# All 128 dot products of the first picked tile in the first ten pairs of expert blocks, none in routing

### What does this kernel compute?

```python
def one(args):
    hb, eb, gb = args
    ub = jnp.take(u_tab, eb, axis=0)
    vb = jnp.take(v_tab, eb, axis=0)
    a = jax.nn.gelu(jnp.einsum('nd,nhkd->nhk', hb, ub), approximate=False)
    return jnp.einsum('nhk,nhkd->nd', gb * a, vb)
```

### What does the change do?

The number of slots done in routing goes from 32 to 0. The ten first pairs take all 128 slots of tile 0 instead of 96, by the same formula; every later pair has the slots it had. The wait in routing for the token row is left out with the dot products.

```diff
-DOTS_EARLY = 32
+DOTS_EARLY = 0
...
-                    if done == 0 and b == 0:
+                    if done == 0 and b == 0 and DOTS_EARLY:
                         dve.wait_ge(S.row_in, 16)
                     for slot in dots(done, b):
                         use(slot)
```

### What did one profiled run look like?

How to read it: one execution, slowest core, us unless ns; L and a number is a source line. 1 busy time by engine, 2 the same in 40 slices (tenths; PEclk the granted TensorE clock), 3 DMA queues, 4 the chain that set the end, 5 groups by cost and what they waited for, 6 DMA issues and landing times.

```text
span 3335.6 us, 43974 instructions
## 1 busy us (share of the span) xinstructions
PE 3045.6 (91%) x16658; PEld 2331.2 (70%) x16658; DVE 2407.0 (72%) x4987; ACT 935.2 (28%) x1271; POOL 1489.0 (45%) x1188
## 2 busy tenths in 40 slices
PE   8899978577888469999999999999999999999997
PEld 1466644245555369988888887888888888788886
DVE  1233324999988878887777777878777777778798
ACT  0111111138888622222222222222122222212222
POOL 0010000425554334346656565656565565666453
PEclk9999989889999879999999999999999999999999
DMA  9711131602222367789999999999999999999883
GB/s 357 212 64 63 57 145 64 208 7 108 108 108 108 151 223 264 265 292 353 366 351 366 359 350 368 353 370 353 355 351 369 349 360 344 352 347 336 307 295 140
DMA packets 305919, 858.73 MB, mean 257 GB/s; under 512 B 25376, under 2 KB 108832, under 8 KB 303984
## 3 DMA queue, kind: packets, MB, share of 16 engines
q0 software_dynamic: 151344, 551.09, 45.1%
q1 hardware_dynamic: 154333, 305.79, 25.6%
q10 hardware_dynamic: 108, 0.22, 0.0%
HBM read 793.86 MB, written 63.15 MB: 257 GB/s over the span
## 4 chain that ended last, share of the span: by engine, by line
PE 50%; DMA 5%; POOL 4%; DVE 3%; issue 2%; ACT 0%; DVEq 0%; SPq 0%; ACTq 0%
PE y_ps L1889 22%; PE a_ps L1870 20%; PE picked_ps L1907 5%; DMA shared<-in_peer_u,ids 3%; PE uT_ps L1857 3%; POOL shared L1453 2%; POOL quad L1464 1%; DMA shared<-in_peer_v,ids 1%; DVE uT_lo L1615 1%; DVE shared L1674 1%; DVE shared L1644 0%; DMA quad<-in_peer_v,idsT 0%; DVE shared L1657 0%; ACT uT_hi L1534 0%; DVE m_lo L1630 0%
## 5 line engine op out<-in xcount | busy, mean ns | idle before, releaser
L1453 POOL DMA_INDIRECT shared<-in_peer_u,ids x480 | 560.7, 1168 | 595.3 <-DVE acts L1657 507.1
L1657 DVE CUSTOM_DVE_ANT_0 shared<-shared 128x1024 f32<-128x1024 f32 x480 | 579.2, 1221 | 173.5 <-DMA shared<-in_peer_u,ids 172.9
L1870 PE MATMUL a_ps<-h_hi,uT_lo 128*128 128x320 f32 x2048 | 643.8, 314 | 1.7 <-DVE h_lo L1786 1.7
L1870 PE MATMUL a_ps<-h_hi,uT_hi 128*128 128x320 f32 x2048 | 633.8, 309 | 0.0
L1870 PE MATMUL a_ps<-h_lo,uT_hi 128*128 128x320 f32 x2048 | 633.8, 309 | 0.0
L1889 PE MATMUL y_ps<-v_hi,m_lo 128*128 128x512 f32 x1280 | 511.5, 400 | 25.7 <-DVE shared L1644 14.6
L1644 DVE TENSOR_TENSOR shared<-shared,y_ps 128x512 f32<-128x512 f32 x630 | 422.5, 685 | 150.2 <-PE y_ps L1889 149.5
L1889 PE MATMUL y_ps<-v_lo,m_hi 128*128 128x512 f32 x1280 | 504.6, 394 | 0.0
L1889 PE MATMUL y_ps<-v_hi,m_hi 128*128 128x512 f32 x1280 | 502.3, 392 | 0.0
L1464 POOL DMA_INDIRECT quad<-in_peer_v,idsT x384 | 443.9, 1156 | 120.1 <-issue 120.1
L1870 PEld LDWEIGHTS a_ps<-h_hi,uT_lo 128*128 128x128 f32 x2048 | 386.1, 189 | 7.2 <-issue 2.1
(11 more groups left out here) (187 smaller groups left out, 4197.2 us busy)
## 6 DMA issues: line engine op xcount, KB each, us to landing
shared<-in_peer_u SPq DMA_DIRECT2D x128, 512.0 KB, 7.5
v_all<-in_peer_v SPq DMA_DIRECT2D x128, 512.0 KB, 7.5
gate_blocks<-dense SPq DMA_DIRECT2D x10, 4096.0 KB, 12.1
gates<-gate_blocks SPq DMA_DIRECT2D x64, 640.0 KB, 22.1
w_ada<-in_w_ada SPq DMA_DIRECT2D x12, 2048.0 KB, 11.7
x_in<-in_x_prompt SPq DMA_DIRECT2D x16, 512.0 KB, 4.5
shared<-in_peer_u,ids POOLq DMA_INDIRECT x480, 8.7
shared<-in_w_in SPq DMA_DIRECT2D x8, 768.0 KB, 13.2
```

The costliest lines, as they stand in the source:

```text
L1453: pool.indirect_dma_start(out=rows[n % 4], out_offset=None, in_=u_table if n < DOTS else v_table, in_offset=bass.IndirectOffsetOnAxis(ap=i ...
L1657: nc.vector.tensor_tensor_reduce(out=rows[n % 4], in0=rows[n % 4], in1=token_row, scale=1.0, scalar=0.0, op0=ALU.mult, op1=ALU.add, accum_ ...
L1870: last = nc.tensor.matmul(a_ps[n][:, 0:GROUP], lhs[s][:, k, :], rhs[:, k, tok], start=k == 0 and m == 0, stop=k == KD - 1 and m == 2)
```

### What were the times without the change?

| | |
|---|---|
| time, median of 3 runs | 3333.01 us (3329.55 to 3342.83) |
| profiled execution: time, span | 3337.24 us, 3335.6 us |
| TensorE (PE) busy | 3045.6 us, 91% of the span |
| VectorE (DVE) busy | 2407.0 us, 72% |
| GpSimd (POOL) busy | 1489.0 us, 45% |
| dot products in experts, L1657 | x480, 579.2 us, mean 1221 ns |
| gathers for them, L1453 | x480, 560.7 us, mean 1168 ns |

### What was predicted before the run?

The prediction took the wait for the vector engine to bound routing's second period and the matrix engine the first ten pairs. 36 us off and 26 us back net about 10 us off 3333: 3324 us, range 3302 to 3346.

### Faster or slower?

Change in run time: +0.92%.

The changed kernel took 3368.82 us (median of 4 runs, 3360.32 to 3371.0) against 3337.18 us before (median of 4 runs): ratio 1.0092, 95% interval 1.0062 to 1.0121, so about 31 us slower. The profiled execution took 3360.32 us, the shortest of the four.

A forecast was written before the change was run, and what follows sets the result against it.

The forecast's parts named there:

- The gain in routing: Routing's second period: without the 32 dot products both engines are ready nearly together, taking 36 us off the path.
- The wait behind the batch: First ten pairs, eighth collecting addition: TensorE stalls about 3.1 us in a pair with 13 dot products, 0.6 with 12.
- The first pair: First of the ten pairs: counted like any pair with 12 dot products, a stall of 0.6 us.
- 26 us given back: First ten pairs: TensorE's stalls behind the batches, 8 x 3.1 + 2 x 0.6 = 26 us lost.
- The sum: Whole kernel: 36 us gained in routing, 26 us given back in the ten pairs, net about 10 us off 3333.
- The other side: Ten pairs: gathers land at 7.9 us in every batch, losing 51 us against 36, time near 3348; slower had chance 0.14.

### Why was the prediction wrong?

The forecast was 3324 us, about 10 us faster, with a chance of 0.14 for a slower kernel; the kernel became 31 us slower.

**Main cause.** The moved dot products have to get their rows through a ring of four buffers. With 13 of them in a pair, five stand in a row ahead of one collecting addition, the last three wait (0.4 to 1.4 us each in one of these pairs) for gathers that could not be issued earlier, the addition comes late, and TensorE, which limits this stage, stands still until its PSUM bank is free. The first ten pairs grew from 295.3 to 354.4 us, 40.5 us of it more waiting of TensorE and 18.6 us the longer time that the same TensorE work took at a lower clock. With eight row buffers and everything else in its place they took 306.7 us, VectorE waited for no gather, and the kernel took 3316.63 us against 3335.13 before.

**The gain in routing: right direction, too large, and its reason half right.** I took 36 us off for 32 dot products that cost 1.14 us each, because I read all of them as standing inside TensorE's wait of 35.97 us. Only 18 of them started in that wait, 14 earlier in the same period. They count all the same, because VectorE sets the length of the period: it idled 0.9 of 77.3 us before, and after the change TensorE still waits 7.87 us for it, so the two engines are not ready nearly together, which is what I had forecast they would be. Routing's second period shortened by 32.2 us. The dot products had partly filled gaps that VectorE has anyway: its idle time in the period rose from 0.9 to 3.9 us, 2.0 of that a new wait for ScalarE's copy of the keys, and its busy time fell by 35.3, not 36.5 us. At the start of the experts stage the profiled runs are 28.6 us apart, and with the 32 dot products left out altogether the kernel took 3306.03 us, 29 us less than before (3335.13).

**The wait behind the batch: right mechanism, somewhat too short.** I gave 3.1 us for a pair with 13 dot products and 0.6 for one with 12, by the landing time of a gather. Seven of the pairs with 13 measure 3.5 to 3.8 us, the last of the ten 6.3, and the pair with 12 that has products to collect 1.35. Together 33.1 us, where my sum had 25.4 for these nine.

**The first pair: another wait, far longer.** My sum treated the first pair as an ordinary one with 12 and gave it 0.6 us for a late addition. It has no products to collect, so that wait can't occur there. But its VectorE work fell behind (5.4 us of waits for gathers), and TensorE's wait for the low part of `m` ahead of its first matmuls into `y_ps` grew from 2.9 to 10.3 us. With eight buffers it was 4.6 us.

**The step that failed: "26 us given back".** This was the sum of the stalls, 8 x 3.1 + 2 x 0.6. It priced each stall as idle time and nothing more, and it had the idle time itself too short, 26 for 40.5 us. Behind each of the nine waits of 3.5 us and longer the granted clock stands at 1.2 instead of 2.4 GHz for some matmuls (starts 0.42 us apart instead of 0.23), and the same products kept TensorE busy 311.0 us instead of 292.4: 18.6 us that the sum did not have, with a granted clock of 0.92 instead of 0.98 over the stretch. The Trainium skill, in "TensorE: Matmul & The Clock Gate", section "What's actually happening", says that the lower clock is the default and that activity releases it. These rows agree: behind a wait of 3.77 us the granted clock is 0.51 from 1336.2 to 1338.3 us and 1.00 from 1340 to 1346 us, after those matmuls. Price of the ten pairs: 33.1 + 7.4 + 18.6 = 59.1 us, the whole of their growth, where I had 26.

**The sum.** -28.6 + 59.1 = 30.5 us at the end of the ten pairs; measured 31 us by the medians. The forecast of -10 is off by about 40 us: 7.4 because routing gave 28.6 and not 36, 14.5 because the waits were 40.5 and not 26, and 18.6, the largest, for the lower clock. The same sum without the clock gives about 12 us slower (40.5 - 28.6): the waits alone turn the sign, and the clock is the larger part of the 31 us. The later pairs run the same instructions; in the two profiled runs they differ by 7.4 us (1845.4 and 1838.0), and the other kernels' traces lie between 1837.3 and 1844.4, so I read nothing into that.

**The other side.** My strongest way to a slower kernel was that gathers land late, at 7.9 us, in every batch. The median landing was 6.0 us, so that is not what happened in most pairs: their waits were 3.5 to 3.8 us where late landings would have given about 5.1, and each long one cost TensorE more than its length. The last pair is an exception: the longest landing among its gathers took 8.8 us, one use waited 3.8 us for its row, and TensorE 6.3 us.

### What carries over to other kernels?

Before moving work under a bottleneck, look at how its data arrive and not only at the idle share of the engine that does it: a ring of four has four rows ready at once, and after that only as many as buffers come back. In one of the pairs with 13 the fifth use of the batch came 7.5 us after the first, in the same buffer (1326.53 to 1334.02); my estimate from it is one row per 7.5 / 4 = 1.9 us, enough for 13 uses spread over a pair of about 30 us, too little for five uses 1.14 us apart. That an even order would do with four buffers was not tried. If TensorE is the bottleneck, price a stall with the slower matmuls behind it: here 40.5 us more waiting brought 18.6 us more busy time. And work that sits in another engine's dependency gaps is worth less than its own duration when it is taken out.

### What did the runs show of the hardware that I had not expected?

Not every stall cost clock. In the changed kernel, slow matmuls (starts 0.42 us apart) stand behind each of the nine waits of 3.5 us and longer and not behind the one of 1.35 us. With eight row buffers they stand behind the first pair's wait of 4.6 us; from there on, over eight waits of 0.85 us each, the granted clock is 1.00 (columns as above):

```profile
1200.00:1475.70 275.70, 268.90 (x1550) 242.22 (x1549) 258.83 (x430) 64.68 (x108) 143.64 (x118) 1.00 0.89 308
```

Between these lengths the length of the wait alone does not decide. The kernel before has slow matmuls behind its wait of 2.93 us (granted clock 0.53 from 1221.2 to 1224.8 us). With the batch moved within the pair, a wait of 1.92 us is followed by matmuls that start 0.43 us apart, and one of 2.12 us by none (granted clock 1.00 from 1233 to 1241 us).

The fall can come after the wait is over. TensorE's timeline with the batch moved within the pair:

```profile
1339.86 0.50 PE L1889 MATMUL y_ps<-v_hi,m_lo 128*128 128x512 f32 x1 [1.95 <-DVE shared L1644]
1340.19 0.39 PE L1889 MATMUL y_ps<-v_lo,m_hi 128*128 128x512 f32 x1
1340.42 0.39 PE L1889 MATMUL y_ps<-v_hi,m_hi 128*128 128x512 f32 x1
1340.65 0.40 PE L1889 MATMUL y_ps<-v_hi,m_lo 128*128 128x512 f32 x1
1340.89 0.53 PE L1889 MATMUL y_ps<-v_lo,m_hi 128*128 128x512 f32 x1
1341.21 0.63 PE L1889 MATMUL y_ps<-v_hi,m_hi 128*128 128x512 f32 x1
1341.64 0.63 PE L1889 MATMUL y_ps<-v_hi,m_lo 128*128 128x512 f32 x1
```

After a wait of 1.95 us the first matmuls run at the full clock (granted clock 0.93 from 1339.8 to 1341.2 us), and from 1341.21 on they start 0.43 us apart although TensorE is busy without a gap (0.50 from 1341.2 to 1343.9 us). That kernel's ten pairs have fewer us of waiting than the changed kernel's (35.6 against 43.4) and as much slow work (312.2 us busy against 311.0).
